# Low parts of eleven weight units made by adding DMAs in the convolution stage, and the taps shared out anew

## The diff under test

For the units 6 to 16 of the stage, VectorE's `split_lo` is gone. In its place ScalarE writes the negated high part into `wlo`, and a DMA that GpSimd issues adds the weights from memory to it. GpSimd issues that of unit 6 after its eighth addition of the first chunk, and those of 2c+3 and 2c+4 at the beginning of chunk c. TensorE waits for that DMA before the unit's chain. The sums of the four shares of taps over all chunks go from 80 to 68 (TensorE), 79 to 71 (ScalarE and GpSimd), 61 to 52 late ones and 28 to 57 own ones (VectorE). The gating of the last chunk goes from the 8th to the 12th tap of its round on VectorE, and the square of the last but two chunks goes behind the products.

```diff
-PE_TAPS = (8, 6, 6, 8, 8, 8, 14, 22)
+PE_TAPS = (8, 6, 6, 4, 6, 6, 14, 18)
-POOL_TAPS = (11, 11, 11, 11, 11, 10, 9, 5)
-LATE_TAPS = (0, 6, 10, 12, 12, 13, 8, 0)
+POOL_TAPS = (11, 10, 9, 9, 9, 9, 8, 6)
+LATE_TAPS = (0, 6, 8, 11, 11, 12, 4, 0)
+FIRST_LOW = 8
+LAST_GATED = 12
+ADDED = tuple(range(6, 17))
...
+        def wait_low(eng, unit, passed=0):
+
+            if is_added(unit):
+                eng.wait_ge(low_added[unit % SLOTS], 16 * added_in_slot(unit))
+            else:
+                eng.wait_ge(lo_done, low_parts(unit) - (0 if isinstance(unit, int) else passed))
...
+                if is_added(unit - SLOTS):
+                    sp.wait_ge(hi_done, unit - SLOTS + 1)
+                elif free is not None:
                     sp.wait_ge(lo_done, free)
...
+            def add_low(e):
+
+                weights = ph["ain"].weights[e ^ 1] if e < 2 * C else ph["aout"].weights[e - 2 * C]
+                pool.wait_ge(low_negated, ADDED.index(e) + 1)
+                nc.gpsimd.dma_start(wlo[:, e % SLOTS, :], weights, accum_op=ALU.add)\
+                    .then_inc(low_added[e % SLOTS], 16)
+
             made = adds = 0
             for c in range(C):
+                for e in (2 * c + AHEAD, 2 * c + AHEAD + 1) if c >= 2 else ():
+                    if e in ADDED:
+                        add_low(e)
...
+                    if c == 0 and k == FIRST_LOW:
+                        add_low(ADDED[0])
...
-                pe.wait_ge(lo_done, p.unit + SLOTS * i + k + 1)
+                wait_low(pe, p.unit + SLOTS * i + k, passed(p))
...
+            def negate_high(e):
+
+                act.wait_ge(hi_done, p.unit + e + 1)
+                nc.scalar.activation(wlo[:, e % SLOTS, :], whi[:, e % SLOTS, :].bitcast(F32), ACT.Copy, scale=-1.0)\
+                    .then_inc(low_negated, 1)
...
                         split_hi(p.unit, 0, 2 * c + 2 + AHEAD)
                         sigmoid(c + 1)
+                        if 2 * c + 2 + AHEAD in ADDED:
+                            negate_high(2 * c + 2 + AHEAD)
...
                         split_hi(p.unit, 0, 2 * c + 3 + AHEAD)
+                        negate_high(2 * c + 3 + AHEAD)
                 else:
+                    square(c - 2)
...
-                        if n == split_at[j] and c < C - 1 and (c or j):
+                        if n == split_at[j] and c < C - 1 and (c or j) and 2 * c + j + AHEAD not in ADDED:
                             split_lo(p.unit, 0, 2 * c + j + AHEAD)
                     if n == gate_at and c < C - 1:
                         evict(c + 1, 0)
-                        if c == C - 2:
-                            gated(C - 1)
+                    if n == gated_at and c == C - 2:
+                        gated(C - 1)
```

More of the change, by code:

```diff
@@ L244, in build @@
         lo_done = sem("lo_done")
+        low_negated = sem("low_negated")
+        low_added = [sem(f"low_added{s}") for s in range(SLOTS)]
         chain_done = sem("chain_done")
@@ L380, in used, with is_added, low_parts, added_in_slot @@
             return 2 * unit + 2 if isinstance(unit, int) and unit < 4 else unit + 5
+        def is_added(unit):
+            return isinstance(unit, int) and unit - ph["ain"].unit in ADDED
+        def low_parts(unit):
+            if isinstance(unit, int):
+                return unit + 1 - sum(ph["ain"].unit + e <= unit for e in ADDED)
+            return unit + 1
+        def added_in_slot(unit):
+            return sum(is_added(e) for e in range(unit % SLOTS, unit + 1, SLOTS))
+        def wait_low(eng, unit, passed=0):
[3 more added lines that the diff above has]
+                eng.wait_ge(lo_done, low_parts(unit) - (0 if isinstance(unit, int) else passed))
+        def passed(p):
+            return len(ADDED) if p.unit > ph["aout"].unit else 0
         def loads(base, i, k):
@@ L396, in load @@
                 elif isinstance(i, int):
-                    free, at = unit - SLOTS + 1, SLOTS * i + k
+                    free, at = low_parts(unit - SLOTS), SLOTS * i + k
                 else:
-                    free, at = sp.snap(unit - SLOTS + 1), sp.snap(SLOTS * i + k)
+                    free, at = sp.snap(unit - SLOTS + 1 - passed(p)), sp.snap(SLOTS * i + k)
                 if p.name == "ain":
@@ L403, in load @@
                     p.weights[bass.ds(at, 1)].rearrange("o p n -> p (o n)")
-                if free is not None:
+                if is_added(unit - SLOTS):
+                    sp.wait_ge(hi_done, unit - SLOTS + 1)
+                elif free is not None:
                     sp.wait_ge(lo_done, free)
@@ L560, in first_chains @@
                 p = ph[name]
-                pe.wait_ge(lo_done, p.unit + n)
+                wait_low(pe, p.unit + n - 1)
                 pe.wait_ge(acc_free, p.chain + n - 4)
@@ L865, in _ @@
             fill(LN_FILL[2])
-            pe.wait_ge(lo_done, p.unit + LN_UNITS)
+            for k in range(LN_UNITS):
+                wait_low(pe, p.unit + k)
             for t in range(C):
@@ L1219, in _ @@
                 products(c, range(2))
-                if c >= 2:
+                if 2 <= c < C - 1:
                     square(c - 2)
@@ L1689, in _ @@
                 gate_at = next((n for n in range(rounds) if issued[n] >= GATE_AT), rounds - 1)
+                gated_at = next((n for n in range(rounds) if issued[n] >= LAST_GATED), rounds - 1)
                 for n in range(rounds):
                     for j in range(2):
-                        if n == split_at[j] and c < C - 1 and (c or j):
+                        if n == split_at[j] and c < C - 1 and (c or j) and 2 * c + j + AHEAD not in ADDED:
                             split_lo(p.unit, 0, 2 * c + j + AHEAD)
```

## The program it belongs to

```python
def conformer_conv(x, w_in, b_in, conv_w, conv_b, ln_g, ln_b, w_out, b_out):
    a, g = jnp.split(x @ w_in + b_in, 2, axis=-1)
    h = a * jax.nn.sigmoid(g)
    h = lax.conv_general_dilated(
        h, conv_w[:, None, :].astype(h.dtype), window_strides=(1,),
        padding=[(CONV_KERNEL - 1, 0)],
        dimension_numbers=("NWC", "WIO", "NWC"),
        feature_group_count=D_MODEL) + conv_b
    h = jax.nn.silu(layer_norm(h, ln_g, ln_b))
    return h @ w_out + b_out
```

## Where the time went without the edit

| what | value |
|---|---|
| time, median of 3 | 1458.26 us (1457.95 to 1458.41) |
| the profiled execution's own time | 1457.93 us |
| its span | 1456.1 us |
| TensorE busy over the span | 1442.8 us, 99% |
| VectorE / ScalarE / GpSimd busy | 929.2 / 631.2 / 210.9 us |
| granted TensorE clock | 1.00 |
| convolution stage, first gated chunk to last collect | 932 to 1047 us |

### One profiled run, no edit

One profiled execution on the slowest core, in us unless ns is written; L12 is line 12 of the kernel. 1 busy time (PEld: TensorE's weight loads), 2 busy tenths in 40 slices (PEclk: granted clock), 3 DMA queues, 4 the chain that ended last, 5 costly groups with the idle time before them and its releaser, 6 DMA issues.

```text
span 1456.1 us, 19997 instructions
## 1 busy us (share of the span) xinstructions
PE 1442.8 (99%) x6852; PEld 1174.9 (81%) x6852; DVE 929.2 (64%) x1330; ACT 631.2 (43%) x999; POOL 210.9 (14%) x155
## 2 busy tenths in 40 slices
PE   9999999999999999999999999999999999999999
PEld 8788888888877898888888888766578888888887
DVE  7877773573645667767754756899998653544532
ACT  7444442342546665444432425777754322222210
POOL 4000000000302241000000004599611000000000
PEclk9999999999999999999999999999999999999999
DMA  5233233232422012332332333243313333232321
GB/s 191 86 101 101 88 103 113 78 104 81 131 81 69 30 60 87 101 102 87 101 116 72 102 96 92 87 130 88 102 33 105 111 102 99 90 104 95 102 94 50
DMA packets 42397, 137.01 MB, mean 94 GB/s; under 512 B 4960, under 2 KB 5984, under 8 KB 42336
## 3 DMA queue, kind: packets, MB, share of 16 engines
q1 hardware_dynamic: 41200, 133.80, 28.5%
q10 hardware_dynamic: 1136, 2.42, 0.4%
HBM read 129.85 MB, written 2.10 MB: 91 GB/s over the span
## 4 chain that ended last, share of the span: by engine, by line
PE 85%; POOL 7%; DVE 4%; ACT 2%; issue 1%; DMA 0%; ACTq 0%; POOLq 0%; DVEq 0%
PE bank L543 27%; PE bank L545 27%; PE bank L544 27%; POOL prod L532 6%; PE bank L691 1%; PE bank L719 1%; PE bank L704 1%; DVE bank L1622 1%; DMA cst<-cst_in 0%; DVE wlo L1273 0%; PE bank L584 0%; DVE hv L1746 0%; ACT res L1025 0%; DVE ylo L1712 0%; ACT whi L891 0%
## 5 line engine op out<-in xcount | busy, mean ns | idle before, releaser
L543 PE MATMUL bank<-xh,whi 128*128 128x512 f32 x1184 | 465.2, 393 | 1.5 <-DVE res L1561 0.7
L545 PE MATMUL bank<-xh,wlo 128*128 128x512 f32 x1184 | 461.2, 390 | 0.0
L544 PE MATMUL bank<-xl,whi 128*128 128x512 f32 x1184 | 461.0, 389 | 0.0
L891 ACT ACTIVATE whi<-raw 128x1024 fp32r<-128x1024 f32 x244 | 255.6, 1050 | 235.1 <-PE bank L545 233.8
L1273 DVE TENSOR_TENSOR wlo<-raw,whi 128x1024 fp32r<-128x1024 f32 x244 | 312.4, 1281 | 43.6 <-ACT whi L891 35.5
L543 PEld LDWEIGHTS bank<-xh,whi 128*128 128x128 f32 x1184 | 222.3, 188 | 55.8 <-issue 7.1
L544 PEld LDWEIGHTS bank<-xl,whi 128*128 128x128 f32 x1184 | 222.4, 188 | 46.7 <-issue 1.2
L545 PEld LDWEIGHTS bank<-xh,wlo 128*128 128x128 f32 x1184 | 222.3, 188 | 46.6
L543 PE MATMUL bank<-ahi,whi 128*128 128x512 f32 x608 | 236.7, 389 | 0.0
L544 PE MATMUL bank<-alo,whi 128*128 128x512 f32 x608 | 236.7, 389 | 0.0
L545 PE MATMUL bank<-ahi,wlo 128*128 128x512 f32 x608 | 236.6, 389 | 0.0
(11 more groups left out here) (183 smaller groups left out, 1315.6 us busy)
## 6 DMA issues: line engine op xcount, KB each, us to landing
raw<-w_ffn_up SPq DMA_DIRECT2D x88, 512.0 KB, 3.4
raw<-w_ffn_down SPq DMA_DIRECT2D x32, 512.0 KB, 3.4
raw<-w_mlp_up SPq DMA_DIRECT2D x32, 512.0 KB, 3.3
raw<-w_mlp_down SPq DMA_DIRECT2D x32, 512.0 KB, 3.3
raw<-w_ain SPq DMA_DIRECT2D x16, 512.0 KB, 3.3
raw<-w_ffn_down SPq DMA_DIRECT2D x16, 384.0 KB, 3.1
raw<-w_qkv SPq DMA_DIRECT2D x12, 512.0 KB, 3.4
raw<-w_wo SPq DMA_DIRECT2D x8, 512.0 KB, 3.5
```

The source lines that it names most:

```text
L543: nc.tensor.matmul(out_, hi, mh, start=first, stop=False)
L544: nc.tensor.matmul(out_, hi, ml, start=False, stop=False)
L545: return nc.tensor.matmul(out_, lo, mh, start=False, stop=last)
L891: nc.scalar.activation(whi[:, s, 0:tiles * P], raw[:, s, 0:tiles * P], ACT.Copy)\
```

## Measured

The edit hardly moved the run time (+0.29%).

The changed kernel takes 1462.58 us (1461.54 to 1463.35), the kernel before 1458.2 us (1457.95 to 1458.41): a ratio of 1.0029, 95% interval 1.0020 to 1.0039. It is slower, by 4.4 us. Its profiled execution took 1462.02 us, with a span of 1460.2 us against 1456.1.

What follows compares the result with a forecast made beforehand. Three engines were taken to share the limit in the convolution stage, with VectorE deciding. From 1458.3 us, 3 us of gain came off and 4 us for unit 7's late DMA went on: 1459 us, between 1452 and 1469.

Steps and rivals of the forecast that it cites:

- TensorE loses 5.3 us of taps: Convolution stage: TensorE loses 12 of 80 taps at 0.44 us each, so 5.3 us go.
- VectorE decides: Convolution stage: of three engines sharing the limit, VectorE's change in work sets the gain, 2 us less, perhaps 3.
- VectorE loses 20.0 us of subtractions and gains 18.0 us of taps and additions, 2 to 3 us less: VectorE in the stage: eleven subtractions (20.0 us) go; 20 taps (15.2) and four `collect` additions (2.8) come.
- GpSimd becomes faster by 12 us and more, and is no longer the limit: GpSimd in the stage: eight additions fewer save 12 us, more without VectorE's subtractions delaying it, less eleven DMA issues.
- Unit 7's DMA is issued at about 964, lands 5 us later, and TensorE starts the chain only at about 969: Start of chunk 2: TensorE's unit 7 chain, formerly finished by 966.66 us, ends at 974 or 975; VectorE wants it near 969.
- 3 to 6 us are given back there: At unit 7: the late adding DMA costs 3 to 6 us, once; counted as 4 in the sum.
- afterwards GpSimd's shorter rounds let it issue earlier: Rounds after unit 7: GpSimd issues later adding DMAs earlier, so the loss of 3 to 6 us comes only once.
- If the adding DMAs are as slow as 10 us, 1475: Strongest slower case: two 10 us DMAs per 15 us round make TensorE wait every second unit; about 1475 us.
- The end, "about 1 us": End of the stage: 18 instead of 22 TensorE taps and 11 instead of 12 VectorE taps give about 1 us.

## Afterwards

### Why the prediction was right about the wait and missed its size

The kernel was forecast at 1459 us, between 1452 and 1469, as no change, with a chance of 0.32 for slower by over 0.2%; it takes 1462.6, 0.29% more, in the range. The main cause: TensorE stands 6.06 us before the chain of weight unit 7, whose low part comes from a DMA that GpSimd issues only when it begins chunk 2, and TensorE then runs at half clock for about 3 us, 1.6 us more. With the first adding DMA of each chunk issued 6 us or more earlier, and nothing else changed, the kernel took 1454.0 us, 8.6 less.

- "TensorE loses 5.3 us of taps": right. The last chunk's 18 taps took 7.95 us against 9.66 for 22, 0.44 each as reckoned, and all chunks together 5.1 us less.
- "VectorE decides": not so. In the kernel before, where three engines were nearly equally busy, the chain of releases from 960 to 1030 us ran over GpSimd's additions for 93.9% of the stretch, in the kernel after over TensorE from 968.85 to 1034 us. With the adding DMAs and the old shares of taps, VectorE had eleven subtractions less, about 20 us, and the stage was only 0.6 us shorter than before once 11.2 us of TensorE's waits and slow clock are taken off. VectorE did decide with the new taps alone, where it never rested (below).
- "VectorE loses 20.0 us of subtractions and gains 18.0 us of taps and additions, 2 to 3 us less": right in sign, too small. From the first gating to the last collect it had 116.0 us, less 1.6 of waits, before; after, 119.3 less 11.3 of waits. So its work fell from 114.4 to 108.0 us, by 6.4. The taps were priced at about 0.76 us each. Taps that each add to the one before start 0.79 us apart. Where own taps (into one accumulator) and late ones (into another) take turns, they start 0.66 us apart, and the new shares let them take turns in chunks 3 to 6, which had late taps only: one kind follows the other directly 50 times in the stage, against 4 before. The eleven subtractions had taken 20.9 us, and the four additions more took 2.3.
- "GpSimd becomes faster by 12 us and more, and is no longer the limit": right. Its additions in the stage took 83.8 us of busy time for 63 instead of 103.1 for 71 (1.33 us each instead of 1.45, with eleven of VectorE's subtractions out of its way), the eleven issues took 9.8, and after the change it waits for ScalarE's products.
- "Unit 7's DMA is issued at about 964, lands 5 us later, and TensorE starts the chain only at about 969": right, it was 963.39, 5.4 us and 968.85.
- "3 to 6 us are given back there", 4 in the sum: this is the term that was most mis-sized. It measured 7.6 us, in two steps. First, the slow clock after the pause was not priced: the chain took 7.25 us and ended at 976.1, not at 974 or 975. Second, the loss was reckoned against the moment at which VectorE would want the chain (969), as if the time by which TensorE runs ahead of VectorE could be spent for nothing. VectorE did wait only 7.06 us there, but TensorE, with chains and taps for all of 15.00 us in each later window, never made up its lead, and VectorE waited for it again (1.8 us at the next chunk and 1.7 at the last gating). In a stage where one engine is without a gap, all of that engine's wait counts: with the issues early it was 7.6 us less and the stage 7.6 us shorter, and with units 7 and 8 issued two additions later it was 4.1 us more and the stage 4.0 us longer.
- The loss comes once, since "afterwards GpSimd's shorter rounds let it issue earlier": it did come once, but the reason given is only half of it, so this step came true partly by luck. With unit 7 issued in chunk 1, or made by VectorE's subtraction again, TensorE waited 4.9 and 5.4 us before unit 9 instead (1460.3 and 1461.3 us). So it is the wait itself that puts TensorE back relative to GpSimd and spares it the next. The rounds' length has its part: with GpSimd's old, longer shares a second wait of 1.0 us followed the first.
- "If the adding DMAs are as slow as 10 us, 1475": didn't happen. They landed in 5.4 to 8.4 us here; with the old shares of taps one took 11.4, and that kernel's later wait was 1.0 us. Other transfers got slower, loads from 3.4 to 5.8 us in the middle, but the version with the early issues had the same bytes and was faster than the kernel before.
- The end, "about 1 us": it gave half of that. From the last gating to the last collect it took 16.6 us instead of 17.0.

The balance: the stage's gain was 4.3 us, where 3 were forecast, the loss 7.6, where 4 were, and 0.8 us arose before the stage by chance; 7.6 + 0.8 - 4.3 is the 4.1 us between the spans. With the early issues, where the wait is gone, the stage was 4.3 us shorter than in the kernel before, which confirms the gain. After the last collect both kernels take the same 408.7 us, so nothing behind the stage changed. Gain and loss were both forecast too small, so their errors partly cancelled: that is luck.

Neither part is worth anything by itself. The new shares of taps without the adding DMAs took 1466.8 us, since VectorE was then overloaded. The adding DMAs with the old shares took 1469.3, since TensorE waited 8.3 us, lost 2.9 more to the slow clock, and had not a gap in which to make them up.

For the price of the adding DMA, the Trainium skill, page "DMA: Bandwidth & Descriptors", section "Anatomy of one DMA — SWDGE (gpsimd) path", has a fit of 2.0 us and the bytes over 436 GB/s; by it 512 KB would be an estimated 3.2 us. The trace differs, 5.4 us at the least in the changed kernel, and the measurement decides. This DMA also adds, and other transfers ran beside it; no run tells the two apart.

### What to carry to other kernels

Work that moves from an engine to a DMA gets a due date: compare the moment of issue plus the landing with the moment when the consumer comes to it, for the first such unit and for every one after it, and put the issue where the landing is early enough in all rounds. Price a stall on the engine that has no gaps in full, with the slow clock of TensorE behind it, even when the engine that seems to set the pace would have needed the result only later. If a wait taken away comes back one round later, it was a phase between two engines and not one late transfer.

### What the runs showed of the hardware

- Dependent and alternating instructions. Timeline of VectorE in the kernel after, late taps (L1688) and own taps (L1678) in turn:

```profile
995.01 0.75 DVE L1678 SCALAR_TENSOR_TENSOR bank<-hc,vec,bank 128x512 f32<-128x512 f32 x1
995.67 0.75 DVE L1688 SCALAR_TENSOR_TENSOR bank<-hc,vec,bank 128x512 f32<-128x512 f32 x1
996.33 0.75 DVE L1678 SCALAR_TENSOR_TENSOR bank<-hc,vec,bank 128x512 f32<-128x512 f32 x1
```

  and in the kernel before, with a subtraction ahead of three taps that each wait for the one before:

```profile
992.90 2.18 DVE L1273 TENSOR_TENSOR wlo<-raw,whi 128x1024 fp32r<-128x1024 f32 x1
995.00 2.32 DVE L1632 SCALAR_TENSOR_TENSOR bank<-hc,vec,bank 128x512 f32<-128x512 f32 x3
```

  In turn they start 0.66 us apart, before the last has ended (0.75). Three in one accumulator take 2.32, so 0.79 apart. In both cases each tap waits on a semaphore, in turn for the tap before the last, in one accumulator for the last one. The Trainium skill, page "VectorE: DVE Perf Modes", section "The DRAIN you can't avoid", says of a row of `tensor_copy` instructions that the semaphore after each costs nothing extra. Here the wait for the instruction just before cost 0.13 us of 0.79 at each tap; the measurement decides.
- A subtraction with both inputs in SBUF took 1.22 us at its shortest and 2.2 us at its longest while GpSimd added, in the same stage, 1.82 in the mean. GpSimd's additions took 1.27 us at their shortest and up to 2.33. With the new taps alone the subtraction's mean was 1.39, and there it was often GpSimd that lost, when the subtraction had started first:

```profile
978.14 1.22 DVE L1326 TENSOR_TENSOR wlo<-raw,whi 128x1024 fp32r<-128x1024 f32 x1
...
978.40 2.12 POOL L574 TENSOR_TENSOR prod<-tapped 128x512 f32<-128x512 f32 x1 [1.19 <-ACT tapped L1233]
```

  The Trainium skill, page "SBUF — State Buffer", section "Who interferes with whom", has it that a Vector instruction with two SBUF inputs contends with a GpSimd one that reads SBUF; the trace agrees. So this work was dearer, for both engines, than its bare length.
- Issuing an adding DMA costs GpSimd about 0.87 us, and 512 KB landed in 5.4 to 8.4 us in the changed kernel. Plain loads of 512 KB took 3.4 us (median) in the kernel before and 5.8 there.
- A pause of TensorE of 4.9 to 8.9 us was followed each time by a slow stretch, which made the next chain 1.6 to 2.9 us longer (7.25 to 8.55 us instead of 5.68). In the changed kernel the granted clock was 0.50 for about 3 us of it, the 1.2 GHz level. The longer pause did not always cost more: 4.92 us of pause cost 2.6, 6.06 cost 1.6.
